# Logarithmic keys in the gated recurrence, softmax reciprocals by token, expert weights first loaded in the router

**Profiler page.** The page is one execution under the profiler, slowest core; times in us unless marked ns, Lnnn a source line. Parts: engine busy times, 40 slices in busy tenths (PEclk is TensorE's granted clock), DMA queues, the critical chain, the costliest instruction groups (busy, mean ns, idle before and its releaser), DMA issues. The chain is left out here.

```text
span 5490.0 us, 67412 instructions
## 1 busy us (share of the span) xinstructions
PE 4272.3 (78%) x26282; PEld 3317.4 (60%) x26282; DVE 2497.6 (45%) x4216; ACT 1643.0 (30%) x3032; POOL 839.3 (15%) x1046
## 2 busy tenths in 40 slices
PE   3799996996978899996668487537977786399994
PEld 1688885774763778885566477514554355366662
DVE  2355555996650376664421277545542241322222
ACT  3122222664120245553221355224422121011110
POOL 2000000110000120000100255322001100222321
PEclk7799997998989899998879788769997997599997
DMA  6222221223641000003422100110042125188895
GB/s 233 56 92 82 87 89 68 94 93 117 180 133 65 30 16 9 9 9 103 147 73 93 66 16 20 36 32 5 9 122 94 54 93 197 34 350 353 338 355 224
DMA packets 387082, 586.92 MB, mean 107 GB/s; under 512 B 102792, under 2 KB 278408, under 8 KB 361040
## 3 DMA queue, kind: packets, MB, share of 16 engines
q1 hardware_dynamic: 323472, 466.45, 25.1%
q0 software_dynamic: 56384, 116.11, 5.9%
q10 hardware_dynamic: 6912, 0.05, 0.1%
HBM read 586.70 MB, written 129.97 MB: 131 GB/s over the span
## 5 line engine op out<-in xcount | busy, mean ns | idle before, releaser
L1759 PE MATMUL mp_acc<-h0T,mp_w 128*128 128x512 f32 (+1 forms) x3456 | 664.0, 356 | 12.5 <-DVE mp_w L1815 12.5
L1759 PEld LDWEIGHTS mp_acc<-h0T,mp_w 128*128 128x128 f32 x3456 | 573.3, 190 | 103.3 <-DVE mp_w L1815 12.9
L1280 DVE TENSOR_REDUCE a_at_mx<-a_at_S 128x1 f32<-128x1280 f32 x128 | 191.0, 1492 | 193.2 <-PE a_at_S L1225 193.2
L414 PE MATMUL n_pt<-constants,n_xn 128*128 128x128 f32 x368 | 82.7, 402 | 196.4 <-DVE n_xn L397 196.3
L637 PE MATMUL m_out_acc<-m_out_w,m_out_a 128*128 128x512 f32 x864 | 204.3, 396 | 19.5 <-DVE m_out_a L699 19.5
L1822 DVE SCALAR_TENSOR_TENSOR mp_ca<-mp_u,m_cw,mp_ca 128x1284 f32<-128x1284 f32 x128 | 199.2, 1556 | 4.5
L414 PEld LDWEIGHTS n_pt<-constants,n_xn 128*128 128x128 f32 x368 | 67.2, 210 | 218.3 <-DVE n_xn L397 216.6
L1225 PE MATMUL a_at_S<-a_kT,a_qT 128*128 128x512 f32 (+1 forms) x768 | 180.9, 372 | 22.4 <-DVE a_at_pT L1267 2.6
L637 PEld LDWEIGHTS m_out_acc<-m_out_w,m_out_a 128*128 128x128 f32 x864 | 163.0, 190 | 57.3 <-DVE m_out_a L699 23.7
L3087 DVE SCALAR_TENSOR_TENSOR moe_sg<-moe_th,moe_gu 128x256 f32<-128x256 f32 x48 | 20.2, 421 | 389.8 <-ACT moe_th L3053 389.8
L1225 PEld LDWEIGHTS a_at_S<-a_kT,a_qT 128*128 128x128 f32 x768 | 135.9, 190 | 72.0 <-issue 46.9
(11 more groups left out here) (569 smaller groups left out, 9259.2 us busy)
## 6 DMA issues: line engine op xcount, KB each, us to landing
mw_gate<-in_moe_w_gate_dram SPq DMA_DIRECT2D x32, 2048.0 KB, 15.1
mw_up<-in_moe_w_up_dram SPq DMA_DIRECT2D x32, 2048.0 KB, 20.2
mw_down<-in_moe_w_down_dram SPq DMA_DIRECT2D x32, 2048.0 KB, 12.4
mp_w<-in_m_in_w_dram SPq DMA_DIRECT2D x48, 512.0 KB, 4.2
scratch_cv<-mp_cv POOLq DMA_DIRECT2D x32, 640.0 KB
n_xw<-in_mod_w_dram SPq DMA_DIRECT2D x8, 2048.0 KB, 11.1
scratch_sz<-mp_zo POOLq DMA_DIRECT2D x16, 640.0 KB, 3.7
ms_cx<-scratch_cv SPq DMA_DIRECT2D x8, 1280.0 KB, 6.1
```

Source lines behind the costliest of these rows:

```text
L414: e = pe.transpose(pt[:, i % 2, k], xn[:, i % 2, k * P:(k + 1) * P], C["ident"])
L1280: v.tensor_reduce(mx[:, i:i + 1], S[i % 2][:, :, :].rearrange("p b n -> p (b n)")[:, 0:nkeys], AX.X, ALU.max).then_inc(mx_done, 1)
L1759: mm = pe.matmul(pp[:, i % BANKS, 0:b - a], w[:, c % 2, k], h[:, k, a:b], start=(t == 0 and k == 0), stop=(t == 2 and k == KD - 1))
```

**Old kernel.**

| what | us |
|---|---|
| median of 3 runs | 5493.89 (5488.27 to 5495.88) |
| the profiled execution's own time | 5491.84 |
| its span | 5490.0 |
| recurrence, scan of one combination to scan of the next | 47.5 |
| recurrence, GpSimd's differences of one combination (L2448 to L2452) | 3252.51 to 3273.42 |
| recurrence, state updates of two neighbouring chunks (L2544) | 3249.56; 3253.58 |
| recurrence, ScalarE's gates of the next combination (L2378 to L2382) | 3274.42 to 3282.56 |
| recurrence, ScalarE's copies of turned keys (L2416), after them | 3283.46 to 3285.84 |
| attention projection, first loads issued; gate rows used by ScalarE | 2533.98; 2537.65 |
| attention projection, weights issued (4 loads) | 2536.17 to 2562.66 |
| expert weights issued (L2875) | 4611.82 to 4616.45 |
| expert norm, its own loads issued (L292, L299) to its last transposed rows | 4616.85 to 4680.86 |
| the cross layer's norm (same function), load issued to last transposed rows | 4157.56 to 4189.54 |
| router, own inputs issued; its first matmul | 4682.58; 4687.33 |
| router, its last weights row written; first indirect store | 4747.31; 4743.35 |

**Reference program.**

```python
# gated recurrence: 4 heads, 2 directions, 1024 tokens, 128 key channels; g is the log decay, k = -expm1(g)
b = jnp.cumsum(gi, axis=2)
decay = jnp.exp(jnp.where(mask[:, :, None], b_t - b_s, -jnp.inf))
attn = jnp.einsum('bhtd,bhsd,bhtsd->bhts', qi, ki, decay)
new_state = jnp.exp(b_last)[..., None] * state + jnp.einsum('bhsd,bhsv->bhdv', ki * jnp.exp(b_last - b), vi)
...
# attention layer: softmax over 1280 keys, 16 heads of 64, 1024 query tokens; then a gate by row and the projection
p = jax.nn.softmax(s, axis=-1)
o = (p @ v).reshape(tokens, 1024) * silu(gate)
x = x + g * (o @ a_out_w)
...
# experts: norm of x, router, then for each block of rows
hb = jax.nn.silu(xb @ w_gate[e]) * (xb @ w_up[e])
out = hb @ w_down[e]
```

**Change tried.** In `recurrence` the softplus of the gate logit, which is minus the logarithm of the key, is added to `b` (new tile `bk`), and the differences of the key side are formed with `bk` in place of `b`. The exponentials then already hold the keys, and only the query half of each level is weighted; the weighting of the last level by GpSimd goes as well, and TensorE's transposes wait for the exponentials alone. The pieces in `WITH` stand at other chunks. In the attention layer the reciprocals are stored as they lie, by token, without transposing them, and are multiplied into the gate rows (`th`) rather than into the transposed values. The six first loads of expert weights are issued in the router's block, behind its own four small loads, rather than in a block of their own ahead of the norm. The diff is cut to its core.

```diff
@@ -1252,6 +1253,8 @@
                         turn(i - 1)
                     if i >= 3:
                         values((i - 3) // 2, (i - 3) % 2)
+                if by_token:
+                    return
                 pe.wait_ge(rc_done, 1)
                 pe.wait_ge(o_out, len(units))
                 pe.transpose(O[0:n, 0, 0:P], rc[:, :], C["ident"]).then_inc(r_mm, 1)
@@ -1315,15 +1320,19 @@
                 for x in range(len(heads) // 2):
                     g.wait_ge(o_out, nq * (x + 1))
                     g.dma_start(heads[2 * x][2], o[:, x % 2]).then_inc(stored[x % 2], 16)
-                g.wait_ge(r_out, 1)
-                g.dma_start(sums, rT[:, :]).then_inc(r_stored, 16)
+                if by_token:
+                    g.wait_ge(rc_done, 1)
+                    g.dma_start(sums, rc[:, :]).then_inc(r_stored, 16)
+                else:
+                    g.wait_ge(r_out, 1)
+                    g.dma_start(sums, rT[:, :]).then_inc(r_stored, 16)
                 for b in range(2):
                     g.wait_ge(stored[b], 16 * len(range(b, len(heads) // 2, 2)))
                 g.wait_ge(r_stored, 16)
 
 
 
-def out_project_t(nc, name, C, aT_dram, w, n, resid, dst, gate=None, silu_rows=None, sums=None):
+def out_project_t(nc, name, C, aT_dram, w, n, resid, dst, gate=None, silu_rows=None, sums=None, token_sums=None):
 
 
     K = w.shape[0]
@@ -1368,6 +1379,8 @@
 
                 if g_ is not None:
                     load_g(0)
+                if ti is not None:
+                    sp.dma_start(ti[:, :, :], token_sums).then_inc(t_in, 16)
                 load_a(0)
 
                 for p in range(2 * G):
@@ -1462,7 +1475,14 @@
                 def silu(i):
                     v.wait_ge(th_done, i + 1)
 
-                    v.scalar_tensor_tensor(out=th[:, i % 2], in0=th[:, i % 2], scalar=1.0, in1=g_[:, i % 2], op0=ALU.add, op1=ALU.mult).then_inc(gs_done, 1)
+                    e = v.scalar_tensor_tensor(out=th[:, i % 2], in0=th[:, i % 2], scalar=1.0, in1=g_[:, i % 2], op0=ALU.add, op1=ALU.mult)
+                    if ti is not None:
+                        e.then_inc(silu_done, 1)
+                        v.wait_ge(silu_done, i + 1)
+                        v.wait_ge(t_in, 16)
+                        x = th[:, i % 2].rearrange("p (h d) -> p h d", d=64)
+                        e = v.tensor_tensor(x, x, ti[:, :, i:i + 1].to_broadcast([P, K // 64, 64]), ALU.mult)
+                    e.then_inc(gs_done, 1)
 
                 def merge(i):
                     for q in range(G):
@@ -1564,8 +1584,9 @@
         heads = [([(qT[:, h], kT[:, h // 4, s]) for s in range(2)],
                   (lambda g: lambda k: vv[:, k, g * 64:(g + 1) * 64])(h // 4),
                   S["aoT"][h // 2 * P:(h // 2 + 1) * P, :]) for h in range(16)]
-        attend_pairs(nc, "a_at", C, heads, LT, T, 64 ** -0.5, S["a_inv"].rearrange("h (q t) -> (h q) t", t=P))
-    out_project_t(nc, "a_out", C, S["aoT"], A["a_out_w"][0], LT, S["h1"][CTX:T, :], S["h2"], gate=S["mod"][0, 1, 2 * D:3 * D], silu_rows=S["ag"], sums=S["a_inv"])
+        attend_pairs(nc, "a_at", C, heads, LT, T, 64 ** -0.5, S["a_inv"].rearrange("h (q t) -> (h q) t", t=P), by_token=True)
+    out_project_t(nc, "a_out", C, S["aoT"], A["a_out_w"][0], LT, S["h1"][CTX:T, :], S["h2"], gate=S["mod"][0, 1, 2 * D:3 * D], silu_rows=S["ag"],
+                  token_sums=S["a_inv"].rearrange("a (b c) -> (a b) c", c=P).rearrange("p (h q) -> p h q", q=LT))
@@ -2351,6 +2374,7 @@
                         sp.dma_start(qr[:, h % 2], S["hfT"][h * P:(h + 1) * P, :]).then_inc(q_in[h % 2], 16)
                     if c >= 2:
                         sp.wait_ge(a_step, 9 * (c - 2) + 9)
+                        sp.wait_ge(b_done, c - 1)
                     r = HH * P * (d + 1) + h * P
                     sp.dma_start(z[:, c % 2], S["hfT"][r:r + P, :]).then_inc(z_in[c % 2], 16)
                     if c == 0:
@@ -2439,23 +2463,21 @@
                     for l in range(LEV):
                         m = 1 << l
                         bv = b_[:, c % 2].rearrange("p (n t) -> p n t", t=2 * m)
+                        kv = bk[:, :].rearrange("p (n t) -> p n t", t=2 * m)
                         xv = X[:, c % 2, l].rearrange("p (n t) -> p n t", t=2 * m)
                         r = m - 1 if d == 0 else m
                         ref = bv[:, :, r:r + 1].to_broadcast([P, LAT // (2 * m), m])
-                        lo, hi = (ref, bv[:, :, 0:m]), (bv[:, :, m:2 * m], ref)
-                        if d == 1:
-                            lo, hi = lo[::-1], hi[::-1]
+                        lo = (ref, kv[:, :, 0:m]) if d == 0 else (bv[:, :, 0:m], ref)
+                        hi = (bv[:, :, m:2 * m], ref) if d == 0 else (ref, kv[:, :, m:2 * m])
                         g.tensor_tensor(xv[:, :, 0:m], lo[0], lo[1], ALU.subtract)
                         g.tensor_tensor(xv[:, :, m:2 * m], hi[0], hi[1], ALU.subtract).then_inc(dl_done, 1)
-                    bv = b_[:, c % 2].rearrange("p (n t) -> p n t", t=P)
+                    bv, kv = (x.rearrange("p (n t) -> p n t", t=P) for x in (b_[:, c % 2], bk[:, :]))
                     e = P - 1 if d == 0 else 0
-                    g.tensor_tensor(X[:, c % 2, LEV].rearrange("p (n t) -> p n t", t=P), bv[:, :, e:e + 1].to_broadcast([P, LT, P]), bv, ALU.subtract).then_inc(dl_done, 1)
+                    g.tensor_tensor(X[:, c % 2, LEV].rearrange("p (n t) -> p n t", t=P), bv[:, :, e:e + 1].to_broadcast([P, LT, P]), kv, ALU.subtract).then_inc(dl_done, 1)
 
                     g.wait_ge(g_done, 2 * (c + 1))
                     g.wait_ge(v_step, c + 1)
-                    g.tensor_tensor(qb[:, c % 2], qb[:, c % 2], qs[:, c % 2], ALU.mult)
-                    g.wait_ge(x_exp, (LEV + 1) * (c + 1))
-                    g.tensor_tensor(X[:, c % 2, LEV], X[:, c % 2, LEV], k_[:, c % 2], ALU.mult).then_inc(x_done, 1)
+                    g.tensor_tensor(qb[:, c % 2], qb[:, c % 2], qs[:, c % 2], ALU.mult).then_inc(q_done, 1)
 
             @block.vector
             def _(v):
@@ -2495,28 +2517,30 @@
                         v.wait_ge(dl_done, (LEV + 1) * (c - 1))
                         v.wait_ge(g_done, 2 * (c - 1))
                     s = slice(None) if d == 0 else slice(None, None, -1)
-                    v.tensor_tensor_scan(b_[:, c % 2][:, s], rst[:, d][:, s], t1[:, s], 0.0, ALU.mult, ALU.add).then_inc(b_done, 1)
+                    v.tensor_tensor_scan(b_[:, c % 2][:, s], rst[:, d][:, s], t1[:, s], 0.0, ALU.mult, ALU.add).then_inc(b_scan, 1)
+                    if c >= 1:
+                        v.wait_ge(dl_done, (LEV + 1) * c)
+                    v.wait_ge(b_scan, c + 1)
+                    v.tensor_tensor(bk[:, :], b_[:, c % 2], z[:, c % 2], ALU.add).then_inc(b_done, 1)
 
                 def queries(c):
                     h, d = combos[c]
                     v.wait_ge(a_step, 9 * c + 9)
                     if c >= 2:
                         v.wait_ge(l_mm, LT * (c - 1))
-                        v.wait_ge(x_done, (LEV + 1) * (c - 1))
+                        v.wait_ge(x_done, LEV * (c - 1))
+                        v.wait_ge(q_done, c - 1)
                     ch.done(v.tensor_tensor(qs[:, c % 2], qb[:, c % 2], qr[:, h % 2], ALU.mult))
 
                 def weigh(c, l):
                     h, d = combos[c]
                     v.wait_ge(x_exp, (LEV + 1) * c + l + 1)
                     m = 1 << l
-                    xv, kv, qv = (a.rearrange("p (n t) -> p n t", t=2 * m) for a in (X[:, c % 2, l], k_[:, c % 2], qs[:, c % 2]))
-                    lo, hi = (kv, qv) if d == 0 else (qv, kv)
-                    v.tensor_tensor(xv[:, :, 0:m], xv[:, :, 0:m], lo[:, :, 0:m], ALU.mult)
-                    v.tensor_tensor(xv[:, :, m:2 * m], xv[:, :, m:2 * m], hi[:, :, m:2 * m], ALU.mult).then_inc(x_done, 1)
-
-
-                WITH = [[], [], [(sums,)], [(queries,)], [(weigh, 0)],
-                        [(weigh, 1), (weigh, 2)], [(weigh, 3)], [(weigh, 4), (weigh, 5)], [(weigh, 6)]]
+                    xv, qv = (a.rearrange("p (n t) -> p n t", t=2 * m) for a in (X[:, c % 2, l], qs[:, c % 2]))
+                    q = slice(m, 2 * m) if d == 0 else slice(0, m)
+                    v.tensor_tensor(xv[:, :, q], xv[:, :, q], qv[:, :, q], ALU.mult).then_inc(x_done, 1)
+
+                WITH = [[], [(sums,)], [(queries,)], [(weigh, 0)], [(weigh, 1)], [(weigh, 2), (weigh, 3)], [(weigh, 4), (weigh, 5)], [(weigh, 6)], []]
 
                 def ahead(c, what):
                     what[0](c, *what[1:])
@@ -2569,7 +2593,7 @@
                 pe.wait_ge(z2_in, 16)
                 for c in range(NC):
                     h, d = combos[c]
-                    pe.wait_ge(x_done, (LEV + 1) * (c + 1))
+                    pe.wait_ge(x_exp, (LEV + 1) * (c + 1))
                     for g in range(2):
                         if 2 * c + g >= 1:
                             pe.wait_ge(k_ev, 2 * c + g)
@@ -2577,6 +2601,8 @@
```

(26 more changed lines are left out.)

**Estimate beforehand.** The prediction took three stages as each bounded differently, with the scalar engine binding the changed recurrence. Recurrence 33, attention projection 19 and expert norm 30 us sum to 82 us less, hence 5412 us, range 5388 to 5442.

**Effect.** New time over old: 0.984, so faster.

The changed kernel takes 5403.54 us (median of 4 runs, 5396.15 to 5405.85) against 5492.02 us (4 runs, 5488.27 to 5495.88): 88.5 us less, ratio 0.984 with a 95% interval of 0.9828 to 0.9851. The profiled execution took 5404.73 us, its span 5402.9 us, 87.1 us less than the span before.

The account below looks back on a forecast made before the run.

Parts of the forecast that it names:

- What would bind after the change: Recurrence: ScalarE binds; exponentials end, the next gates take 8.1 us, only then comes the copy of turned keys.
- The size of a period: Recurrence, scan to scan: from 47.5 us to about 43 us, 4.5 us less.
- What in the change does it: Recurrence: 7 weightings of about 1.3 us go per direction, a 1.5 us addition comes, the scan moves 4 us earlier.
- A shorter first preparation: Recurrence, before the steady periods: counted with the shorter period towards 33 us, without a size of its own.
- the term of 33 us: Recurrence: gain from a period 4.5 us shorter, seven times over, with a shorter first preparation.
- two waits for the broadcast reciprocals: Attention projection: 19.95 us idle before the first division, second tile also waiting; first product ends 17 to 20 us earlier.
- The dropped transpose: Attention, reciprocals no longer transposed: included in the projection's 19 us, without a size of its own.
- later tiles would not gain: Attention projection: tiles after the first are bound by TensorE; no size given.
- 12 MB ahead of the norm's tiles: Expert norm: first tile squared 36 us after 12 MB of weights were queued ahead; moving them gains 30 us.
- The slower router: Router: its own small loads may be slowed a little by the weights behind them; no size given.
- The strongest way to end slower: Weights hold the router's inputs 36 us, and delayed GpSimd makes each direction 3 us longer: about 5510 us; slower 0.02.

**Why the prediction was right, and where a step of it missed.**

The prediction said 5412 us (5388 to 5442), 82 us less, from three stages: recurrence 33, attention projection 19, expert norm 30. Measured: 5403.5 us, 88.5 less, and by the traces 34.7, 20.7 and 28.6 us. No single change makes the outcome. The largest part is the recurrence, and there the main cause is that the scan, and with it all pieces of the next combination's preparation, is issued one chunk earlier: with only that list changed and both halves still weighted, the recurrence took 385.9 instead of 407.1 us (21.2 less), and with the logarithmic keys but the old list only 7.2 us less than before; with both it took 372.4 us. Next to it stand the expert weights that no longer run ahead of the norm (31.2 us, less 2.6 in the router) and the reciprocals that the projection no longer waits for (20.7 us).

- **What would bind after the change.** The prediction said that ScalarE would, with the gates of the next combination ahead of the copy of turned keys. Right: TensorE was idle 8.00 us for that copy in five of the seven periods, and with the copies moved ahead of the gates the kernel took 5389.7 us, 13.9 us less.
- **The size of a period.** It was put at about 43 us, 4.5 less; it measured 44.3, 3.2 less. The prediction gives no sum for its 43, but it named a scan 4 us earlier and an addition of 1.5 us, which leaves 2 us for the halved weightings. Walked in the traces, the path from the copy of turned keys to the next scan got 4.7 us shorter, the start of GpSimd's differences after the scan came 1.3 us later (the addition), the differences took 21.9 us instead of 20.9, and the copy no longer waited 0.9 us behind the gates. The mis-sized term is what the halved weightings give in a period: 0.9 us, less the 1.0 us by which the differences grew.
- **What in the change does it.** The prediction put the halved weightings and the earlier scan side by side, since VectorE ran without a gap to the end of the period. This step failed for the steady periods. VectorE's last weighting ended at 3282.51 and ScalarE's last gate at 3282.56: two chains ended together, so shortening one alone gave nothing. With the halved weightings and the old list the period was 47.8 us, no gain at all. With both halves weighted and the new list it was 44.3 us on average, as in the changed kernel: VectorE was busy 36.5 of 47.5 us before, and its gaps lay early in the period, where the earlier scan filled them. There another chain bound it, TensorE's last chunk behind VectorE's late maskings, so that the two kernels come to the same 44.3 us is partly chance.
- **The ends.** "A shorter first preparation" was named and is there: 3.3 us from the first scan to the first masking. Not in the sum was the last combination. No gates follow it, so only VectorE's weightings bound it before (the copy of its keys then waited 8.63 us for the transposes), and halving them counts in full: the time from the first masking of the seventh combination to the last output fell from 77.2 to 65.3 us, 11.9 us. Six periods of 3.25 us, 3.3 and 11.9 make the 34.7. The short periods and the missing end nearly cancelled, so that the term of 33 us came out near the measured one is luck in two of its parts.
- **Attention projection.** 17 to 20 us were forecast from two waits for the broadcast reciprocals; 20.7 came. The waits are about two thirds: with the broadcast loads issued again but waited for by nobody, 6.8 us came back, as they held up the first weights behind them. The dropped transpose was worth 0.1 us (from the reciprocal to the stage's first load 5.5 us before, 5.4 after), since the store of the reciprocals still has to land. That later tiles would not gain was right (0.1 us in seven tiles), though TensorE waits 2.25 us per tile for VectorE's gate rows, before and after, so that they are not bound by TensorE alone.
- **Expert norm.** 30 us were forecast from 12 MB ahead of the norm's tiles. The norm took 37.8 us from its first issue instead of 64.0, and the block that issued the loads (5.0 us) went: 31.2 us. The slower router was named without a size: 2.6 us, as its last small load took 5.6 us to land instead of 3.0. The strongest way to end slower, the weights overtaking the router's inputs and holding them 36 us, did not come: these were issued first and were held up by 2.6 us. (The parts named for that case, 36 us, and 3 us more for each of seven periods in place of the recurrence's 33 us of gain, give about 5502 us and not 5510.) With the weights ahead of the norm on another queue the kernel took 5425.1 us and the first tile still came 29.4 us after its issue. There the two queues took turns, and the norm's own queue spent its turns on a 4 KB load of 1024 single elements ahead of the rows. The run shows that a second queue did not replace the later issue; it does not show that it could not.
- **The rest.** 2.4 us of lead stood before any changed code ran, and account for most of what the three stages leave of the 87.1 us. The same mark varies by 8.3 us among the eight traces, so this is variation between executions and no effect of the change.

**What to carry to other kernels.**

When work for the next round is threaded between the chunks of this one, walk every chain to the point where they meet, and note by how much each is late. Here two chains met within 1 us, and half of one engine's weightings bought nothing in a period until the start of both was moved; on the engine that runs without a gap to the end, first ask where in the period its gaps lie. After such a move look for the next in-order queue that holds a short, urgent instruction (a copy of 0.6 us) behind long ones that nobody needs yet (8.1 us of gates). Large prefetches did best behind the small loads of a stage that computes for longer than they take. Before you try a second queue instead, look at what stands first in it: a load of single elements uses up one turn for each.

**What the runs showed of the hardware.**

- Twelve megabytes issued from ScalarE's queue 5 us ahead, and a 4 KB load of 1024 single elements on SyncE's queue: the packets alternated one for one (898, nearly all of 8 KB, against 874 tiny ones in 17 us, at 411 GB/s in all), so that the 4 KB took 25.8 us to land and the 512 KB load behind it was in use 29.4 us after its issue. With nothing large ahead the same two took 3.3 and 4.1 us.
- Loads that spread 4 KB of memory over 64 partitions (256 KB written by each) took 9.8 to 14.6 us to land in the kernel before, the plain 512 KB loads ahead of them 3.8 to 9.1 us. With the spread loads issued again and unused it was 9.6 to 17.2 and 5.4 to 17.7 us, so that a part of these times is waiting in the queue.
- After 8 us in which TensorE was idle its granted clock over the next 4.6 us was 0.53, and 14 matmuls took 3.19 us; without that idleness it was 1.00 and the same 14 took 1.73 us.
- GpSimd's subtractions of 128x512 elements took 1.03 to 2.5 us, and VectorE's products of the same size 0.68 to 2.85 us. The Trainium skill's page "SBUF — State Buffer", section "SBUF: two separate sides", says that VectorE with two inputs in SBUF and GpSimd take a shared port in turn, each for a whole instruction. The spread is what that would give; no run tested it. By that rule fewer products should shorten the differences; here the total stayed at 20.9 us with all of them under the new list and was 21.9 us with half of them and the addition, so the freed time did not reach GpSimd.
